# Order of the products inside a round of the experts: the light pair's first products move between the heavy ones, its turn and output into the same round

**Trace summary.** One profiled execution on the slowest core, in us unless ns is written; L12 is line 12 of the kernel. 1 busy time (PEld: TensorE's weight loads), 2 busy tenths in 40 slices (PEclk: granted clock), 3 DMA queues, 4 the chain that ended last, 5 costly groups with the idle time before them and its releaser, 6 DMA issues.

```text
span 2614.5 us, 30114 instructions
## 1 busy us (share of the span) xinstructions
PE 2438.5 (93%) x12442; PEld 1679.6 (64%) x12442; DVE 786.4 (30%) x1665; ACT 307.0 (12%) x801; POOL 6.1 (0%) x31
## 2 busy tenths in 40 slices
PE   3988999998879999999999999989899999779999
PEld 2734677783466667667666666655757775546776
DVE  5576223435630001001100111034621213681212
ACT  1200100110010000000000000020211112151111
POOL 0000000000000000000000000000000000000000
PEclk9995999999589999999999999999899999799999
DMA  9730457720059997998899889953124343303440
GB/s 407 282 147 0 159 219 309 300 97 0 0 224 389 383 385 300 381 384 360 326 381 381 335 354 380 380 240 142 49 91 151 145 161 128 121 1 121 145 161 24
DMA packets 55404, 584.70 MB, mean 224 GB/s; under 512 B 6256, under 2 KB 6512, under 8 KB 8432
## 3 DMA queue, kind: packets, MB, share of 16 engines
q1 hardware_dynamic: 53424, 577.73, 55.7%
q10 hardware_dynamic: 1856, 5.21, 0.5%
HBM read 581.86 MB, written 1.05 MB: 223 GB/s over the span
## 4 chain that ended last, share of the span: by engine, by line
PE 88%; DVE 9%; issue 1%; ACT 1%; DMA 1%; SPq 0%; DVEq 0%; ACTq 0%
PE bank L694 18%; PE bank L812 16%; PE bank L708 8%; PE bank L823 8%; PE bank L839 8%; PE bank L540 7%; PE bank L668 4%; PE bank L856 4%; PE bank L565 4%; PE bank L652 2%; PE bank L513 1%; PE bank L801 1%; PE bank L641 1%; PE bank L879 1%; PE bank L609 1%
## 5 line engine op out<-in xcount | busy, mean ns | idle before, releaser
L694 PE MATMUL bank<-h_t,ring 128*128 128x256 f32 x2112 | 470.9, 382 | 2.2 <-DVE h_t L1278 1.4
L694 PEld LDWEIGHTS bank<-h_t,ring 128*128 128x128 f32 x2112 | 404.9, 192 | 83.5 <-issue 28.6
L812 PEld LDWEIGHTS bank<-scr,ring 128*128 128x128 f32 x3584 | 409.0, 192 | 63.6 <-issue 63.6
L812 PE MATMUL bank<-scr,ring 128*128 128x128 f32 x3584 | 424.0, 277 | 2.3 <-issue 2.3
L1702 DVE TENSOR_TENSOR scr<-bank,scr 128x128 f32<-128x128 f32 x168 | 49.0, 291 | 763.8 <-ACT scr L2282 763.8
L708 PE MATMUL bank<-ring,proj 128*128 128x512 f32 x528 | 237.4, 593 | 0.5 <-DVE proj L1564 0.4
L823 PE MATMUL bank<-ring,scr 128*128 128x512 f32 x448 | 216.2, 605 | 0.0
L839 PE MATMUL bank<-ring,scr 128*64 128x256 f32 x1792 | 205.8, 382 | 0.0
L839 PEld LDWEIGHTS bank<-ring,scr 128*64 128x64 f32 x1792 | 123.7, 137 | 99.0 <-issue 42.4
L1556 DVE SCALAR_TENSOR_TENSOR proj<-bank,cols,proj 128x254 f32<-128x254 f32 (+1 forms) x176 | 76.8, 478 | 349.3 <-ACT proj L2261 344.7
L540 PE MATMUL bank<-ring,h_t 128*128 128x384 f32 (+1 forms) x576 | 167.4, 452 | 0.2 <-DVE scr L1830 0.2
(11 more groups left out here) (414 smaller groups left out, 1687.8 us busy)
## 6 DMA issues: line engine op xcount, KB each, us to landing
ring<-in_stream SPq DMA_DIRECT2D x366, 1536.0 KB, 8.1
gate<-in_b_ada ACTq DMA_DIRECT2D x3, 512.0 KB, 10.0
x<-in_x ACTq DMA_DIRECT2D x1, 1024.0 KB, 11.8
out<-x SPq DMA_DIRECT2D x4, 256.0 KB, 2.0
cols<-in_cols SPq DMA_DIRECT2D x1, 963.5 KB, 6.1
rows<-in_rows ACTq DMA_DIRECT2D x1, 732.0 KB, 13.2
ws<-in_sgu_w ACTq DMA_DIRECT2D x2, 256.0 KB, 7.7
proj<-in_b_ada ACTq DMA_DIRECT2D x1, 512.0 KB, 5.1
```

The costliest lines, as they stand in the source:

```text
L694: last = mm(b[:, u * T:(u + 1) * T], w[:, u, k, :], h_t[:, k, :], start=(k == 0), stop=(k == KD - 1))
L812: last = mm(bank[i][:, u * CAP:(u + 1) * CAP], w[:, u, k, :], hg[:, k, 0:CAP], start=(k == 0), stop=(k == KD - 1))
```

**Old kernel.**

| | before |
|---|---|
| time, median of 3 runs | 2618.18 us (2616.41 to 2618.45) |
| the profiled execution | 2616.07 us, its span 2614.5 us |
| TensorE (PE) busy | 2438.5 us, 93% |
| VectorE (DVE) busy | 786.4 us, 30% |
| ScalarE (ACT) busy | 307.0 us, 12% |
| queue of the weight stream | 577.73 MB, 55.7% of 16 DMA engines' span |
| heavy first products, L812 | 3584 matmuls, 424.0 us |
| light first products, L839 | 1792 matmuls, 205.8 us |
| heavy output, L823 | 448 matmuls, 216.2 us |
| light output, L856 | 448 matmuls, 108.5 us |

**Computes.**

```python
def swiglu(x, w1, w3, w2):
    return (jax.nn.silu(x @ w1) * (x @ w3)) @ w2

def moe_swiglu(x, w_router, w1, w3, w2):
    bn, s, d = x.shape
    t = x.reshape(bn * s, d)
    logits = (t @ w_router).astype(jnp.float32)
    top_val, top_idx = lax.top_k(logits, TOP_K)
    top_w = jax.nn.softmax(top_val, axis=-1)
    combine = jnp.sum(jax.nn.one_hot(top_idx, N_EXPERTS, dtype=jnp.float32) * top_w[..., None], axis=1)
    out = jnp.zeros_like(t)
    for e in range(N_EXPERTS):
        out = out + combine[:, e:e + 1].astype(t.dtype) * swiglu(t, w1[e], w3[e], w2[e])
    return out.reshape(bn, s, d)
```

**Change tried.** In a round the light pair's first products now stand between the two heavy first products, and its turn and its output stand at the end of the same round; before, its first products came after the first heavy output, and its output came in the middle of the following round. ScalarE and VectorE take the three activations in the new order (IN_QUAD gives an activation's place in it), and the gather of the next pair waits for the turn's copy, as both use bank 3.

```diff
--- before.py
+++ after.py
@@ -106,6 +106,9 @@
 
 
 FFN_AT = [0, DENSE_SETS, 2 * DENSE_SETS]
+
+
+IN_QUAD = {0: 1, 2: 2, 1: 3}
 
 
 def heads(blk):
@@ -785,12 +788,14 @@
 
                 def act_of(p, q, i):
 
-                    pe.wait_ge(sems("moe_act"), 3 * (QUADS * p + q) + i + 1)
+                    pe.wait_ge(sems("moe_act"), 3 * (QUADS * p + q) + IN_QUAD[i])
 
                 def gather(p):
 
                     pe.wait_ge(sems("pick_ready"), 4 * (p + 1))
                     for j, u in enumerate((0, 3, 1, 0)):
+                        if j == 1 and p:
+                            pe.wait_ge(sems("turn_out"), QUADS * p)
                         if j == 2 and p:
                             act_of(p - 1, QUADS - 1, 1)
                         if j == 3:
@@ -843,8 +848,6 @@
                 def turn_light(p, q):
 
                     act_of(p, q, 2)
-                    if q == QUADS - 1 and p < N_HEAVY - 1:
-                        pe.wait_ge(sems("gathered_act"), 4 * (p + 1) + 2)
                     nc.tensor.transpose(bank[3][:, 0:P], act_l, ident[:, :]).then_inc(sems("turn_full"), 1)
 
                 def output_light(p, q):
@@ -909,19 +912,17 @@
                     pe.wait_ge(sems("gathered_act"), 4 * (p + 1))
                     for q in range(QUADS):
                         hidden_heavy(p, q, 0)
-                        if q:
-                            output_light(p, q - 1)
-                        elif p:
+                        if q == 0 and p:
                             scatter(p - 1)
+                        hidden_light(p, q)
                         hidden_heavy(p, q, 1)
                         output_heavy(p, q, 0)
-                        hidden_light(p, q)
+                        turn_light(p, q)
                         if q == QUADS - 1 and p < N_HEAVY - 1:
                             gather(p + 1)
                         output_heavy(p, q, 1)
-                        turn_light(p, q)
+                        output_light(p, q)
                     spread_turns(p)
-                    output_light(p, QUADS - 1)
                 scatter(N_HEAVY - 1)
 
             def attention(units, scores, turn, values):
@@ -1698,7 +1699,7 @@
 
                 def act_out(p, q, i, dst, gate_, src):
 
-                    dve.wait_ge(sems("moe_silu"), 3 * (QUADS * p + q) + i + 1)
+                    dve.wait_ge(sems("moe_silu"), 3 * (QUADS * p + q) + IN_QUAD[i])
                     v.tensor_tensor(dst, src, gate_, ALU.mult).then_inc(sems("moe_act"), 1)
 
                 def scattered(p):
@@ -1747,6 +1748,7 @@
                         act_out(p, q, 0, act_h[:, 0, :], sg_h[:, 0, :], bank[0][:, CAP:2 * CAP])
                         if q == 0 and p:
                             scattered(p - 1)
+                        act_out(p, q, 2, act_l, sg_l, bank[2][:, P:2 * P])
                         act_out(p, q, 1, act_h[:, 1, :], sg_h[:, 1, :], bank[1][:, CAP:2 * CAP])
                         if q == 1:
                             wpicks(p)
@@ -1760,11 +1762,10 @@
                             dve.wait_ge(sems("sum_gated"), q - 1)
                             v.tensor_tensor(x[:, t, hs], x[:, t, hs], yacc[:, t, hs], ALU.add
                                             ).then_inc(sems("sum_added"), 1)
-                        act_out(p, q, 2, act_l, sg_l, bank[2][:, P:2 * P])
+                        dve.wait_ge(sems("turn_full"), QUADS * p + q + 1)
+                        v.tensor_copy(turned_l, bank[3][:, 0:P]).then_inc(sems("turn_out"), 1)
                         if q == QUADS - 1 and p < N_HEAVY - 1:
                             gathered(p + 1)
-                        dve.wait_ge(sems("turn_full"), QUADS * p + q + 1)
-                        v.tensor_copy(turned_l, bank[3][:, 0:P]).then_inc(sems("turn_out"), 1)
                     n = n0 + 4 * (QUADS * p + QUADS - 1) + 1
                     dve.wait_ge(sems(f"free{n % NSLOT}"), n // NSLOT + 1)
                     for hh in range(2):
@@ -2278,7 +2279,7 @@
 
                 def silu(p, q, i, dst, src):
 
-                    act.wait_ge(sems("moe_hidden"), 3 * (QUADS * p + q) + i + 1)
+                    act.wait_ge(sems("moe_hidden"), 3 * (QUADS * p + q) + IN_QUAD[i])
                     a(dst, src, ACT.Silu).then_inc(sems("moe_silu"), 1)
 
                 gathered(0)
@@ -2292,8 +2293,8 @@
                 for p in range(N_HEAVY):
                     for q in range(QUADS):
                         silu(p, q, 0, sg_h[:, 0, :], bank[0][:, 0:CAP])
+                        silu(p, q, 2, sg_l, bank[2][:, 0:P])
                         silu(p, q, 1, sg_h[:, 1, :], bank[1][:, 0:CAP])
-                        silu(p, q, 2, sg_l, bank[2][:, 0:P])
                     if p < N_HEAVY - 1:
                         gathered(p + 1)
                     n = n0 + 4 * (QUADS * p + QUADS - 1) + 3
```

**Estimate beforehand.** The prediction took TensorE to bound the experts, with the 56 rounds costing the same. Adding +1.5 us at the entry and about +0.4 us at the end gave +2 us: 2620 us, range 2612 to 2632.

**Outcome.** New time over old: 1.010, so slower.

The changed kernel takes 2641.21 us (median of 6 runs, 2630.29 to 2664.49) against 2617.15 us for the kernel before (6 runs): a ratio of 1.010, 95% interval 1.0055 to 1.0144. That is 24 us slower.

A forecast was written before the change was run, and what follows sets the result against it.

The forecast's parts named there:

- The round of TensorE keeps its 16.55 us: In the experts: matmuls are only reordered without a hole, so the 56 rounds of 16.55 us should cost the same.
- SiLU, multiplication and the turn's copy: Waits in each expert round, 0.3 us each, claimed to stay hidden because other products stand between in both orders.
- switches between kinds of product: In each expert round: may move it some hundredths of a microsecond either way; 0.15 us cheaper would give about 2611 us.
- The slack of the fourth set: In each ordinary expert round: weights land at 19.1 us, needed at 20.2; about 1 us left, so no stall.
- The entry: Start of the experts: first four weight sets land at about 766.8, light product wants them at 765.3; +1.5 us once.
- The end: End of the last pair: the spread's transposes come behind the light output, VectorE's copies finish later; about +0.4 us.
- The other side of the forecast: Whole kernel: the outcome slower by over 0.2%, given a chance of 0.26.
- The strongest way to slower: Expert rounds: fourth set lands 0.5 us beyond the slack in most, 50 stalls, about 2645 us; slower by over 0.2%: 0.26.
- no change: Whole kernel: a time within 0.2% of the kernel before, given a chance of 0.58.

**Why the prediction was wrong.**

I forecast 2620 us, within 2612 to 2632, and the same time as before as the likeliest; it became 2641.21 us, 1.0% slower (0.55 to 1.44%).

**The main cause.** Each round of TensorE uses four weight sets of 1.5 MB, streamed through a ring of seven slots. In the changed order the light first products want the fourth set of a round about 7.2 us after it is asked for, which is when the first heavy output of the round before has released its slot, and that set takes 6.0 to 9.2 us to land. In 27 of 55 rounds it was late. In one profile TensorE waited 24.6 us for the stream in the experts and in a second one 27.1 us, where the kernel before waited 0. With the order of the stream alone changed, so that the light sets come ahead of the second heavy one, and TensorE's order left as changed, the kernel took 2616.63 us, the time of before.

**The round of TensorE keeps its 16.55 us: right.** Rounds without a wait are 16.55 and 16.56 us apart. SiLU, multiplication and the turn's copy stayed hidden. What the forecast left out is small: a round with a wait lost 0.08 us beyond the wait. With the turn and output in the same round, but the light first products behind both heavy ones, the kernel took 2617.49 us. The forecast also said that switches between kinds of product may move a round by some hundredths of a microsecond. That held for this order. But with the light first products moved early and their output left in the next round, a round without a wait took 16.20 us, 0.35 us less.

**The slack of the fourth set: this step failed.** I said that with the shortest landing seen, 6.2 us, the set lands at 19.1 us into the round and is needed at 20.2, so about 1 us is left and no ordinary round stalls. The limit was placed right: from request to need 7.3 us by the forecast, about 7.2 as measured. The landing was mis-sized. The row it came from read 6.2, 8.1 and 9.7 us as shortest, median and longest. I took the shortest for the set, without a reason for it, and so set a single best value against a limit that half of the landings exceed. The measured median is 7.3 us and the longest 9.2. TensorE sets the end, and what it waits in one round is not made up by a round whose set lands early, so the mean of the excess counts and not the mean of the landings: 27 waits of 0.84 us on average are 22.7 us, and the entry's 1.9 makes 24.6.

What makes one landing 6.1 us and the next 8.7 is shown in part. It is the last part of a set that varies: of the sixteen semaphore updates that make up a landing, fourteen had come 6.4 us after the request at the latest in all 55 rounds (6.3 in the second execution of the same kernel), and only the last came after 6.0 to 9.2 us (6.0 to 9.4). So the 6.2 us of the forecast is about right for all of the set but its last one or two sixteenths. Why such a part falls behind stays open. The queue had all but run dry when a late set was asked for (37 GB/s in that microsecond), but a set that landed in 6.1 us was also asked for with a nearly idle queue (25 GB/s in the microsecond around the request), so an empty queue doesn't separate the two.

By the Trainium skill, DMA: Bandwidth & Descriptors, Anatomy of one DMA — SWDGE (gpsimd) path, a transfer on that path takes about 2.0 us plus its bytes at 436 GB/s, and most of the fixed part is the receipt of the last byte. The transfers here are issued by SyncE and not on that path, so the fit is only the nearest one; as an estimate by it a set of 1.57 MB would take 5.6 us. The shortest landing here, 6.0 us, is near it, but the median of the fourth sets is 7.3 us and the longest 9.2; the measurement decides, and a best fit is no bound for a deadline. On the receipt the trace differs for these transfers: the last packet of the set requested at 864.5 us ended at 878.46 and its landing was at 878.75 us, 0.3 us later, while the first packet of the set requested at 877.15 us started at 878.10, about 0.95 us after the request.

**The entry: right.** I gave +1.5 us for the light product waiting for the first four sets. It waited 1.89 us, at 767.43 us, once, and 2.17 us in the second execution.

**The end: right in kind, and smaller.** I gave +0.4 us for the spread's transposes behind the light output. It was 0.17 us: the last scatter waits 1.47 us for VectorE's copy where it waited 1.30 us for ScalarE's before.

**The other side of the forecast.** The strongest way to slower was named: 50 stalls of 0.5 us, 2645 us. It came as fewer and longer ones, 27 of 0.84 us on average in the profiled execution. What was wrong was to hold it less likely than no change, and to end the range at 2632 us.

**What to carry to other kernels.**

When work is reordered on an engine that has no holes, look first at what its operands come through. For each transfer write down the time from the release of its buffer to its first use and set it against the longest landing in the trace, not the shortest: here 7.2 us against landings of 6.0 to 9.2 cost 24 us, and about 10.9 us against landings of up to 9.9 cost nothing. And keep the order in which a ring is filled the same as the order of use; when the one changes, change the other.

**What the runs showed of the hardware.**

- Transfers of the same size, asked for in the same place of a regular round, landed after 6.0 to 9.2 us in one execution. Fourteen of the sixteen parts of such a landing never took more than 6.4 us; the spread lies in the last one or two.
- Moving the light first products early without their output cost more (53.6 us) than moving both (24 to 27 us). In that kernel the stream fell to 262 to 307 GB/s for five microseconds while its engines counted as busy, beside 406 to 442 just before. The cause was not isolated. Its rounds without a wait took 16.20 us, 0.35 us less than in the kernel before and in the changed one.
- TensorE's granted clock stood at 0.50 (the 1.2 GHz level) for 68 us of the attention in one execution, with its matmuls busy for 67 of them, and for 13.5 us in another execution of the same program. The first took 905.8 us from the last scatter to the end and the second 887.0, so 18.8 us came with the low clock, almost as much as the change itself, and two single profiles would have given the change twice its price.
